# Strassen products for the two full token tiles of a decoder step's projections

## The chip, the core and the metric

The kernel runs on one core of a Trainium2 chip. The metric is device time in microseconds. The engines in the text are TensorE (PE; PEld is its loading of weights), VectorE (DVE), ScalarE (ACT), GpSimd (POOL) and SyncE (SP), which issues most DMAs. Each engine works through its own program in order; engines wait for one another by semaphores. All data are float32; each product of the program leaves two matmul records in the trace.

## The reference, cut to what matters

One layer of a decoder for 256 prompt tokens and 64 sample tokens (8 sequences of 8), width 2048. What the change touches are the three projections:

```python
kv = jnp.einsum("bmd,dc->bmc", rms_norm(mem, g_mem), w_mem_kv)      # 256 x 2048 @ 2048 x 1024
z = jnp.einsum("bsd,dc->bsc", rms_norm(x, g_mix), w_in)              # 320 x 2048 @ 2048 x 4608
h = x + jnp.einsum("bsc,cd->bsd", mixed, w_out)                      # 320 x 2048 @ 2048 x 2048
```

Between the second and the third stand a gated MLP over chunks, a dilated window attention of 16 heads (for prompt and samples) and an attention into 256 memory tokens; keys, queries and the MLP's v are normalised first. Behind the third stand a router and a mixture of 32 experts.

## The kernel before, in words

**Chunks, quarters, units.** A projection's output is made in chunks of 512 columns: two of memory keys and values, nine of z, four of the output. The contraction runs over 16 blocks of 128, in four quarters of four. The weights of one quarter (1 MB) are one load, number i: 0 to 7 memory, 8 to 43 z, 44 to 59 output. For z and output there are three token tiles, of 128, 128 and 64 rows. A unit is one tile with one quarter: four products of 512 columns for a full tile (L529), four pairs of 256 columns for the small tile (L532). A chunk of z is twelve units, and the 108 units of z are the steps s = 0 to 107 that the engines' programs count: s % 3 is the tile, s // 12 the chunk.

**What goes on beside the units.** After unit s, PE does what tables name for step s: transposes of normalised chunks (`turn`, at `TURN_AT`), prompt heads in pairs (`PAIR_AT`: scores, two steps later the transposes of the shares, three steps later the values), eight sample groups of seven steps from `START` on (`qk` three times, `turn_s`, `pv`, then `fold`), four memory heads (`MHEAD_AT`), the memory attention of the samples and the gate. VectorE and ScalarE run the same loop over s: VectorE softens scores and takes maxima (`soften`, `head_max`), shares (`head_share`), copies out, and the norms: `squares_of` at the steps of `NORM_AT`, `normalise` one step later, with a power on GpSimd between (L1539). ScalarE does exponentials, copies transposes back and evicts z (`evict`, L982), one tile in each of a chunk's last three steps. PE's `turn` waits for `normed`, `turn_s` for `sexp`, `pv` for `spt_ready`.

**Start.** PE does quarters 0 to 3, then five products for the bias table (L553), quarters 4 to 7, then s = 0. VectorE scales the memory, copies the table, scales x in four quarters (L1148) and enters its loop over s with the norm of the memory keys; PE needs it after step 3.

**Weights.** A ring of four slots; load 12 + j is issued when unit 3j + 2 is done.

**Output and experts.** Four chunks of twelve units; the gate's results are transposed between the first units (`gate_turn`). VectorE adds each tile to the residual (L1384) and scales it. Eight pieces of the experts' weights, 2 MB each, are loaded ahead: four during the output, three at its end, the last once the routing is known; then a ring of eight.

## Time and profile before

| | |
|---|---|
| three runs, median | 1206.12 us (1206.07 to 1208.24) |
| the profiled execution, its own time | 1208.52 us |
| its span | 1206.7 us |
| mean clock granted to PE | 0.973 |
| PE busy | 1102.0 us, 91% |
| VectorE busy | 347.6 us, 29% |
| ScalarE busy | 206.9 us, 17% |
| DMA | 385.36 MB, mean 319 GB/s |

How to read it: the profile is one execution. Busy is the time in which an engine worked on records; a record of PE holds its pipeline too, so records overlap, and the spacing of their starts tells the pace. Idle time in brackets stands before the row, with the engine and line that ended it. A 1.00 of PEclk is 2.4 GHz, 0.50 is 1.2 GHz. Steps are found by counting units.

### The profile page before, as it was taken

What the parts mean: (1) busy time and instruction counts of PE and PEld (TensorE: products, weight loads), DVE (VectorE), ACT (ScalarE), POOL (GpSimd) and SP (SyncE); (2) the same over time, 40 slices, a digit from 0 to 9 for tenths busy, and PEclk for the clock granted to TensorE, in tenths of its full rate; (3) what the DMA queues carried; (4) which work ended last, traced back from release to release, by engine and by line L of the source; (5) the groups of instructions that cost most, each with busy time, mean ns of one, the idle gap of its engine ahead of it and who ended that gap; (6) DMA issues with size and microseconds to landing.
All of it is one profiled execution on the core that took longest, in us unless ns stands there. A gap on an engine that the chain in (4) does not pass through costs nothing.

```text
span 1206.7 us, 15618 instructions
## 1 busy us (share of the span) xinstructions
PE 1102.0 (91%) x6519; PEld 468.6 (39%) x6519; DVE 347.6 (29%) x704; ACT 206.9 (17%) x424; POOL 39.8 (3%) x38
## 2 busy tenths in 40 slices
PE   8999999999999999999999996899879788887885
PEld 3344444554444544554444442333223222222222
DVE  2222012341311352330101115344233424233323
ACT  1300101221112231511001023211111111111010
POOL 0111010010100000010000000000000000000000
PEclk9899999999999999999999997999999999999998
DMA  9997236888999979642864135999999999999994
GB/s 326 337 345 305 101 132 267 343 321 342 355 363 374 366 282 375 270 162 95 330 247 174 70 133 213 427 427 426 427 428 427 429 428 428 427 427 426 426 426 165
DMA packets 38678, 385.36 MB, mean 319 GB/s; under 512 B 4815, under 2 KB 7503, under 8 KB 10159
## 3 DMA queue, kind: packets, MB, share of 16 engines
q1 hardware_dynamic: 36048, 376.87, 78.0%
q0 software_dynamic: 1568, 5.62, 1.6%
q10 hardware_dynamic: 1008, 2.10, 0.5%
q8 instruction: 41, 0.67, 0.2%
q14 instruction: 13, 0.11, 0.0%
HBM read 376.67 MB, written 7.90 MB: 319 GB/s over the span
## 4 chain that ended last, share of the span: by engine, by line
PE 73%; DMA 18%; DVE 5%; ACT 2%; issue 1%; POOL 1%; ACTq 0%; DVEq 0%; SPq 0%; POOLq 0%
PE ps L529 31%; DMA arena<-w_gu 14%; PE ps L532 7%; PE ps L922 5%; PE ps L892 5%; PE ps L875 4%; PE ps L694 4%; PE ps L906 3%; PE ps L661 3%; DMA arena<-w_dn 3%; DMA arena<-mem_t 2%; PE ps L899 1%; PE ps L927 1%; PE ps L677 1%; DVE stat L1261 1%
## 5 line engine op out<-in xcount | busy, mean ns | idle before, releaser
L529 PE MATMUL ps<-arena 128*128 128x512 f32 x944 | 427.9, 602 | 0.8 <-DVE arena L1138 0.5
L529 PEld LDWEIGHTS ps<-arena 128*128 128x128 f32 x944 | 173.3, 191 | 209.2 <-issue 206.4
L892 PE MATMUL ps<-arena,cst 128*32 128x512 f32 x1024 | 127.7, 632 | 39.6 <-DMA arena<-w_gu 38.6
L875 PE MATMUL ps<-arena 128*32 128x512 f32 (+1 forms) x768 | 96.2, 615 | 6.5 <-DVE arena L1464 6.5
L532 PE MATMUL ps<-arena 128*64 128x256 f32 x832 | 101.3, 385 | 0.0
L906 PE MATMUL ps<-arena,cst 128*32 128x512 f32 x512 | 68.3, 654 | 21.4 <-DVE cst L1491 20.1
L892 PEld LDWEIGHTS ps<-arena,cst 128*32 128x32 f32 x1024 | 33.0, 115 | 129.3 <-issue 87.2
L1489 DVE STREAM_TRANSPOSE cst<-ps 128x512 f32<-128x512 f32 x31 | 22.2, 717 | 191.8 <-PE ps L875 191.8
L532 PEld LDWEIGHTS ps<-arena 128*64 128x64 f32 x832 | 55.1, 136 | 46.4 <-issue 22.3
L922 PE MATMUL ps<-arena 128*128 128x512 f32 x128 | 58.5, 611 | 9.6 <-ACT arena L1118 9.6
L1507 DVE COPY arena<-ps 32x512 f32<-32x512 f32 x64 | 44.2, 691 | 52.8 <-PE ps L906 51.8
L1110 ACT COPY arena<-ps 128x512 f32<-128x512 f32 x32 | 18.7, 585 | 203.0 <-PE ps L892 203.0
L875 PEld LDWEIGHTS ps<-arena 128*32 128x32 f32 (+1 forms) x768 | 22.9, 113 | 77.2 <-issue 77.2
L1115 ACT COPY arena<-ps 32x512 f32<-32x512 f32 x64 | 36.8, 575 | 84.1 <-PE ps L906 83.3
L1514 DVE TENSOR_TENSOR arena<-ps,arena 128x512 f32<-128x512 f32 x64 | 44.3, 692 | 22.8 <-PE ps L922 22.8
L1384 DVE TENSOR_TENSOR arena<-ps,arena 128x512 f32<-128x512 f32 (+1 forms) x16 | 8.9, 557 | 125.7 <-PE ps L529 123.3
L694 PE MATMUL ps<-arena 128*32 128x256 f32 (+1 forms) x704 | 44.0, 383 | 0.1
L1539 POOL TENSOR_TENSOR stat<-stat,nhalf 128x24 f32<-128x24 f32 (+4 forms) x9 | 25.0, 2779 | 546.4 <-DVE stat L1171 347.4
L899 PEld LDWEIGHTS ps<-gv,arena 128*128 128x128 f32 x256 | 31.0, 191 | 27.6 <-issue 26.0
L661 PE MATMUL ps<-arena 128*32 128x512 f32 (+1 forms) x384 | 39.3, 527 | 0.7 <-issue 0.7
L922 PEld LDWEIGHTS ps<-arena 128*128 128x128 f32 x128 | 24.3, 195 | 38.3 <-issue 27.6
L982 ACT ACTIVATE arena<-ps,stat 128x512 f32<-128x512 f32 (+1 forms) x36 | 20.8, 577 | 95.3 <-PE ps L529 84.6
(236 smaller groups left out, 741.6 us busy)
## 6 DMA issues: line engine op xcount, KB each, us to landing
arena<-w_gu SPq DMA_DIRECT2D x64, 2048.0 KB, 32.4
arena<-w_dn SPq DMA_DIRECT2D x32, 2048.0 KB, 31.2
arena<-w_proj SPq DMA_DIRECT2D x43, 1024.0 KB, 8.0
arena<-kc SPq DMA_DIRECT2D x16, 2048.0 KB, 7.7
arena<-vc SPq DMA_DIRECT2D x16, 2048.0 KB, 8.9
arena<-w_o SPq DMA_DIRECT2D x16, 1024.0 KB, 4.8
arena<-kc SPq DMA_DIRECT2D x8, 1024.0 KB, 8.1
arena<-vc SPq DMA_DIRECT2D x8, 1024.0 KB, 9.2
```

What stands on the lines that cost most here:

```text
L529: last = mm(ps[:, bank + t, :], src[:, kt, r0:r0 + m], wring[:, i % QTR, k, :], start=start, stop=stop)
L532: last = mm(ps[64 * j:64 * j + 64, bank + t, 0:256], src[:, kt, r0:r0 + m], wring[:, i % QTR, k, 256 * j:256 * j + 256], start=start, stop ...
L661: last = mm(ps[32 * g:32 * g + 32, 6, 0:w], qpad[:, e * 128 + 32 * g:e * 128 + 32 * g + 32], kp[j][:, e, :], start=half == 0, stop=half == 1)
L694: last = mm(ps[32 * g:32 * g + 32, 7, 0:256], pt_s[0:w, t, 32 * g:32 * g + 32], v, start=t == 0, stop=t == VT)
L875: last = mm(ps[32 * j:32 * j + 32, 1, :], pm[0:m, t, 32 * s:32 * s + 32], n2[0:m, t, 512 * j:512 * j + 512], start=t == 0, stop=t == 2)
L892: last = mm(ps[g:g + 32, 0, :], xgT[:, s % 2, kt, :], gate_up[(3 * s + h) % RING][:, k, :], start=kt < 4, stop=kt >= KT - 4)
L899: last = mm(ps[:, 2, 32 * f:32 * f + 32], part[:, 128 * f:128 * f + 128], sel, start=True, stop=True)
L906: last = mm(ps[32 * g:32 * g + 32, 3, :], actT[:, j, :], down[(3 * s + 2) % RING][:, j, 512 * g:512 * g + 512], start=j == 0, stop=j == 1)
L922: mm(ps[:, 4 + n, :], pwT[:, t * P:(t + 1) * P], y4[:, 512 * n:512 * n + 512], start=True, stop=True).then_inc(comb_mm, 1)
L1115: copy(y4[32 * b:32 * b + 32, 512 * g:512 * g + 512], ps[32 * g:32 * g + 32, 3, :]).then_inc(ye_copied, 1)
L1507: V.tensor_copy(y4[32 * b:32 * b + 32, 512 * g:512 * g + 512], ps[32 * g:32 * g + 32, 3, :]).then_inc(ye_copied, 1)
L1514: V.tensor_tensor(hh, ps[:, 4 + n, :], hh, ALU.add).then_inc(added[t], 1)
```

## The change

For the two full tiles of the memory values, of all nine chunks of z and of the first three output chunks, a quarter's work is cut in blocks: token tiles 0 and 1, contraction blocks in pairs (even, odd), output columns in halves of 256. The eight block products become seven (P1 to P7, Winograd's form). Unit t = 0 becomes the plain unit: P1, P2, P3, with weights as loaded. Unit t = 1 becomes the mixed unit: P5, P7, P6, P4, with mixtures of weights. The small tile stays, in another bank. Memory keys and the last output chunk stay as they are.

VectorE makes four mixtures of weights for each such quarter (`mix_weights`, one set of four buffers, refilled as PE's `mix_used` frees them), four mixtures of tokens for each quarter of the memory, of x and of the attention's output (`mix_tokens`), and per chunk, after the last quarter, sums of the products (`add_products`, `add_fourth`); ScalarE first copies P1 into the output (`first_product`), then scales or applies Gelu in place (`evict`, now whole at a chunk's last step). Since the product regions fill banks 0 to 2 and half of 7, the attention's banks are fewer: pairs are four steps apart, memory heads two, and a pair's scores wait for the last pair's output. The weight ring has three slots; loads are issued under number 11 + j at the same point. Expert pieces 3 and 4 are issued later (after output units 36 and 45, instead of 24 and 42).

```diff
-        W_RING = KT * COLS
-        A_W, A_KV = 0, W_RING
+        A_W, A_T = 0, SLOTS_W * K4 * COLS
+        A_KV = A_T + 4 * 2 * HALF
...
+SLOTS_W = 3
+HALF = COLS // 2
-GATE_AT = 100
-PAIR_AT = (38, 41, 44, 47, 74, 77, 80, 83)
-MHEAD_AT = (92, 93, 94, 95)
+GATE_AT = 101
+PAIR_AT = (37, 41, 45, 49, 71, 75, 79, 83)
+MHEAD_AT = (92, 94, 96, 98)
...
+        def regions(v):
+            r = 6 if v in (0, 11) else 0
+            return r, r + 1, r + 2, 14, r + 3, r + 4, r + 5
...
+            def product(v, j, left, right, first, opens, final):
+                for a in range(2):
+                    last = mm(psum[:, regions(v)[j - 1]], left[a], right[:, a], start=first and opens and a == 0,
+                              stop=final and a == 1, skip_group_check=True)
+                return last
+
+            def plain_products(i, v, src, kq, mix, first, final):
+                b11, _, b21, b22 = w_blocks(i)
+                pe.wait_ge(w_loaded[i % SLOTS_W], w_count(i))
+                pairs = [(kq * K4 + 2 * a, kq * K4 + 2 * a + 1, kq * K4 // 2 + a) for a in range(2)]
+                if first and 2 <= v <= 10:
+                    pe.wait_ge(products_added, 4 * (v - 1) + 1)
+                product(v, 1, [src[:, e, tokens[0]] for e, _, _ in pairs], b11, first, True, final)
+                product(v, 2, [src[:, o, tokens[0]] for _, o, _ in pairs], b21, first, False, final)
+                if first and 2 <= v <= 10:
+                    pe.wait_ge(products_added, 4 * (v - 1) + 3)
+                product(v, 3, [mix[3][:, n] for _, _, n in pairs], b22, first, True, final).then_inc(unit_done, 1)
+
+            def mixed_products(i, v, src, kq, mix, first, final):
+                m = 4 * (i - 4)
+                pairs = [(kq * K4 + 2 * a + 1, kq * K4 // 2 + a) for a in range(2)]
+                pe.wait_ge(w_mixed, m + 1)
+                product(v, 5, [mix[0][:, n] for _, n in pairs], wmix[:, 0], first, False, final).then_inc(mix_used, 1)
+                pe.wait_ge(w_mixed, m + 2)
+                product(v, 7, [mix[2][:, n] for _, n in pairs], wmix[:, 2], first, True, final).then_inc(mix_used, 1)
+                pe.wait_ge(w_mixed, m + 3)
+                product(v, 6, [mix[1][:, n] for _, n in pairs], wmix[:, 1], first, False, final).then_inc(mix_used, 1)
+                pe.wait_ge(w_mixed, m + 4)
+                if first and 2 <= v <= 10:
+                    pe.wait_ge(z_ready, 4 + 3 * (v - 1))
+                elif first and v:
+                    pe.wait_ge(products_added, 4) if v == 1 else pe.wait_ge(h_ready, 3 * (v - 10))
+                product(v, 4, [src[:, o, tokens[1]] for o, _ in pairs], wmix[:, 3], first, True, final).then_inc(unit_done, 1)
...
-                unit(2 * QTR + s // 3, 0, t, xT, q, q == 0, q == QTR - 1)
+                if t == 0:
+                    plain_products(2 * QTR + s // 3, 1 + ch, xT, q, x_mix, q == 0, q == QTR - 1)
+                elif t == 1:
+                    mixed_products(2 * QTR + s // 3, 1 + ch, xT, q, x_mix, q == 0, q == QTR - 1)
+                else:
+                    small_unit(2 * QTR + s // 3, 7, HALF, xT, q, q == 0, q == QTR - 1)
...
+            def first_product(v, last_unit, out):
+                act.wait_ge(unit_done, last_unit)
+                r = regions(v)[0]
+                copy(out[:, 0:4:3], psum[:, r:r + 1].to_broadcast([P, 2, HALF])).then_inc(first_copied, 1)
...
+            def mix_tokens(src, mix, q, ready):
+                v = src[:, q * K4:(q + 1) * K4].rearrange("p (a b) n -> p a b n", b=2)
+                a11, a12, a21, a22 = v[:, :, 0, tokens[0]], v[:, :, 1, tokens[0]], v[:, :, 0, tokens[1]], v[:, :, 1, tokens[1]]
+                s1, s2, s3, s4 = (m[:, q * K4 // 2:(q + 1) * K4 // 2] for m in mix)
+                link(V.tensor_tensor(s1, a21, a22, ALU.add))
+                V.tensor_tensor(s2, s1, a11, ALU.subtract)
+                link(V.tensor_tensor(s3, a11, a21, ALU.subtract))
+                V.tensor_tensor(s4, a12, s2, ALU.subtract).then_inc(ready, 1)
+
+            def mix_weights(i):
+                m, u = 4 * (i - 4), 3 * (i - 5)
+                b11, b12, b21, b22 = w_blocks(i)
+                dve.wait_ge(w_loaded[i % SLOTS_W], w_count(i))
+                if m:
+                    dve.wait_ge(mix_used, u + 1)
+                V.tensor_tensor(wmix[:, 0], b12, b11, ALU.subtract).then_inc(w_mixed, 1)
...
+                V.tensor_tensor(wmix[:, 3], b21, wmix[:, 1], ALU.subtract).then_inc(w_mixed, 1)
+
+            def add_products(v, out):
+                r = regions(v)
+                dve.wait_ge(first_copied, v + 1)
+                dve.wait_ge(mix_used, 12 * v + 12)
+                V.tensor_tensor(out[:, 0:4:3], out[:, 0:4:3], psum[:, r[1]:r[5] + 1:r[5] - r[1]], ALU.add).then_inc(products_added, 1)
...
+            def add_fourth(v, out):
+                dve.wait_ge(products_added, 4 * v + 3)
+                dve.wait_ge(unit_done, mixed_unit(4 * v + 7) + (v > 0))
...
+                dve.wait_ge(xt_scaled, q + 1)
+                mix_tokens(xT, x_mix, q, x_mixed)
+                if q == 0:
+                    add_products(0, quarters(mv))
+                    add_fourth(0, quarters(mv))
+                    mix_weights(8)
...
+                if s % 12 == 10:
+                    add_products(1 + s // 12, quarters(z[:, HOME[s // 12], 0:2]))
+                if s % 12 == 11:
+                    add_fourth(1 + s // 12, quarters(z[:, HOME[s // 12], 0:2]))
...
+                if s % 3 == 1:
+                    mix_weights(9 + s // 3)
...
-                    weights(12 + s // 3)
+                    weights(11 + s // 3)
```

**VectorE at the start.** Before, the last scaling of x stands right ahead of the norm of the memory keys (L1169 to L1191), and then the next chunk's norm:

```order
L1148 TENSOR_TENSOR arena<-arena,cst 128x1280 [waits s_xt3]
L1169 TENSOR_TENSOR arena<-arena 128x1024 [waits z_ready,s_cst]
L1170 TENSOR_REDUCE stat<-arena 128x8 [waits dv]
L1171 TENSOR_SCALAR stat<-stat 128x8 [waits dv]
L1183 TENSOR_TENSOR arena<-arena,stat 128x512 [waits rs_ready,s_gv]
L1183 TENSOR_TENSOR arena<-arena,stat 128x512
L1191 TENSOR_TENSOR arena<-arena,gv 128x512 [waits dv]
L1191 TENSOR_TENSOR arena<-arena,gv 128x512
L1169 TENSOR_TENSOR arena<-arena 128x1536 [waits z_ready,po]
```

Now (L1319 scales, L1261 to L1264 mix tokens, L1346 to L1368 are the norm, L1273 is the first mixture of weights 9); ahead of these rows stand, in this order, the scaling and mixing of quarter 0, the memory's sums, the mixtures of weights 8, and scaling and mixing of quarters 1 and 2:

```order
L1261 TENSOR_TENSOR arena<-arena 128x256 [waits xt_scaled]
L1262 TENSOR_TENSOR arena<-arena 128x256 [waits dv]
L1263 TENSOR_TENSOR arena<-arena 128x2x128
L1264 TENSOR_TENSOR arena<-arena 128x256 [waits dv]
L1346 TENSOR_TENSOR arena<-arena 128x1024 [waits z_ready,s_cst]
L1347 TENSOR_REDUCE stat<-arena 128x8 [waits dv]
L1348 TENSOR_SCALAR stat<-stat 128x8 [waits dv]
L1360 TENSOR_TENSOR arena<-arena,stat 128x512 [waits rs_ready,s_gv]
L1360 TENSOR_TENSOR arena<-arena,stat 128x512
L1368 TENSOR_TENSOR arena<-arena,gv 128x512 [waits dv]
L1368 TENSOR_TENSOR arena<-arena,gv 128x512
L1273 TENSOR_TENSOR arena<-arena 128x512 [waits mix_used,w_loaded0]
```

The norm of the memory keys moved behind token mixtures and sums, and mixture 9 behind the norm.

**VectorE from chunk 0 to chunk 1.** Before, nothing stands between one norm and the next but the eviction that it waits for:

```order
L1169 TENSOR_TENSOR arena<-arena 128x1536 [waits z_ready,po]
L1170 TENSOR_REDUCE stat<-arena 128x24 [waits dv]
L1171 TENSOR_SCALAR stat<-stat 128x24 [waits dv]
L1183 TENSOR_TENSOR arena<-arena,stat 128x512 [waits rs_ready]
L1183 TENSOR_TENSOR arena<-arena,stat 128x512 x2
L1191 TENSOR_TENSOR arena<-arena,gv 128x512 [waits dv]
L1191 TENSOR_TENSOR arena<-arena,gv 128x512 x2
```

Now (L1280, L1284: the last mixtures of weights 12; L1302: the fourth sum; L1273: mixture 13):

```order
L1280 TENSOR_TENSOR arena<-arena 128x512 [waits w_mixed,mix_used]
L1284 TENSOR_TENSOR arena<-arena 128x512 [waits w_mixed,unit_done]
L1302 TENSOR_TENSOR arena<-arena,ps 128x256 [waits unit_done,products_added]
L1346 TENSOR_TENSOR arena<-arena 128x1536 [waits z_ready,po]
L1347 TENSOR_REDUCE stat<-arena 128x24 [waits dv]
L1348 TENSOR_SCALAR stat<-stat 128x24 [waits dv]
L1360 TENSOR_TENSOR arena<-arena,stat 128x512 [waits rs_ready]
L1360 TENSOR_TENSOR arena<-arena,stat 128x512 x2
L1368 TENSOR_TENSOR arena<-arena,gv 128x512 [waits dv]
L1368 TENSOR_TENSOR arena<-arena,gv 128x512 x2
L1273 TENSOR_TENSOR arena<-arena 128x512 [waits mix_used,w_loaded1]
```

The fourth sum, which the eviction needs, stands behind the mixtures of the next quarter, and the mixtures after it behind the norm.

**PE at step 3.** Before (L532 small tile of step 2, L529 steps 3 and 4, L579 the key's transposes):

```order
L532 MATMUL ps<-arena 64x256 [waits w_loaded0,z_ready]
L532 MATMUL ps<-arena 64x256 x7
L529 MATMUL ps<-arena 128x512 [waits w_loaded1,xt_scaled]
L529 MATMUL ps<-arena 128x512 x3
L579 MATMUL ps<-cst,arena 128x128 [waits z_ready,normed]
L579 MATMUL ps<-cst,arena 128x128
L529 MATMUL ps<-arena 128x512 [waits w_loaded1]
L529 MATMUL ps<-arena 128x512 x3
```

Now (L575 small tile, L583 products, L665 transposes):

```order
L575 MATMUL ps<-arena 64x256 [waits w_loaded2]
L575 MATMUL ps<-arena 64x256 x7
L583 MATMUL ps<-arena 128x256 [waits w_loaded0,x_mixed]
L583 MATMUL ps<-arena 128x256 x5
L665 MATMUL ps<-cst,arena 128x128 [waits z_ready,normed]
L665 MATMUL ps<-cst,arena 128x128
L583 MATMUL ps<-arena 128x256 [waits w_mixed]
L583 MATMUL ps<-arena 128x256
```

The transposes stay where they were; the products around them are six and eight halves instead of four and four wholes, and the mixed ones wait for VectorE.

## Rows read from the trace of the kernel before

**Rows 1.** Page: chain of waits by engine; groups, columns as the page names them.

```profile
PE 73%; DMA 18%; DVE 5%; ACT 2%; issue 1%; POOL 1%; ACTq 0%; DVEq 0%; SPq 0%; POOLq 0%
...
L529 PE MATMUL ps<-arena 128*128 128x512 f32 x944 | 427.9, 602 | 0.8 <-DVE arena L1138 0.5
...
L532 PE MATMUL ps<-arena 128*64 128x256 f32 x832 | 101.3, 385 | 0.0
```

**Rows 2.** Windows: us, busy of five engines, clock, DMA share, GB/s; experts' start.

```profile
735.00:740.00 5.00, 4.37 (x24) 0.84 (x24) 0.86 (x4) 0.00 (x0) 0.00 (x0) 0.64 0.00 0
...
745.00:750.00 5.00, 4.36 (x43) 1.69 (x36) 0.94 (x2) 1.74 (x3) 0.00 (x0) 1.00 0.98 416
```

**Rows 3.** Timeline, PE, output stage: start us, us, engine, line, form, records.

```profile
599.30 7.13 PE L529 MATMUL ps<-arena 128*128 128x512 f32 x16
606.36 1.95 PE L532 MATMUL ps<-arena 128*64 128x256 f32 x16
```

**Rows 4.** Timeline, PE, attention: products of 256 columns, products of 128.

```profile
525.28 0.60 PE L644 MATMUL ps<-arena 128*128 128x256 f32 x2
...
525.71 0.59 PE L645 MATMUL ps<-arena 128*128 128x256 f32 x2
...
246.58 1.50 PE L600 MATMUL ps<-cst,arena 128*128 128x128 f32 x12
```

**Rows 5.** Groups by form, VectorE; and one row of its timeline.

```profile
L1191 DVE TENSOR_TENSOR arena<-arena,gv 128x512 f32<-128x512 f32 x20 | 12.7, 687 | 0.2
...
L1148 DVE TENSOR_TENSOR arena<-arena,cst 128x1280 f32<-128x1280 f32 x4 | 6.0, 1492 | 7.9 <-DMA arena<-x_t 7.8
...
9.01 0.42 DVE L1134 TENSOR_TENSOR arena<-arena,cst 128x256 f32<-128x256 f32 x1 [0.57 <-DMA arena<-mem_t]
```

**Rows 6.** Timeline, PE and VectorE, first 85 us.

```profile
41.05 36.87 PE L529 MATMUL ps<-arena 128*128 128x512 f32 x80
...
83.27 0.38 PE L579 MATMUL ps<-cst,arena 128*128 128x128 f32 x2
...
71.88 1.23 DVE L1169 TENSOR_TENSOR arena<-arena 128x1024 f32<-128x1024 f32 x1 [5.08 <-ACT arena L965]
...
77.76 1.29 DVE L1191 TENSOR_TENSOR arena<-arena,gv 128x512 f32<-128x512 f32 x2
```

**Rows 7.** Timeline, ScalarE, VectorE and PE, from chunk 0 to 1.

```profile
107.51 0.95 ACT L982 ACTIVATE arena<-ps,stat 64x256 f32<-64x256 f32 x2 [1.20 <-PE ps L532]
...
108.56 1.76 DVE L1169 TENSOR_TENSOR arena<-arena 128x1536 f32<-128x1536 f32 x1 [29.51 <-ACT arena L982]
...
118.57 1.89 DVE L1191 TENSOR_TENSOR arena<-arena,gv 128x512 f32<-128x512 f32 x3
...
120.52 0.71 PE L577 MATMUL ps<-cst,arena 128*128 128x128 f32 x4 [0.49 <-DVE arena L1191]
```

**Rows 8.** Timeline, VectorE and PE, attention, samples 0 and 2.

```profile
199.55 0.29 DVE L1203 SCALAR_TENSOR_TENSOR arena<-ps,arena 128x128 f32<-128x128 f32 x1 [2.00 <-PE ps L592]
...
202.72 1.55 DVE L1261 TENSOR_REDUCE stat<-arena 128x1 f32<-128x1344 f32 x1
...
205.87 0.66 PE L677 MATMUL ps<-cst,arena 128*128 128x128 f32 x4 [1.50 <-ACT arena L1014]
...
286.21 0.66 PE L677 MATMUL ps<-cst,arena 128*128 128x128 f32 x4 [2.16 <-ACT arena L1014]
...
286.71 3.60 PE L529 MATMUL ps<-arena 128*128 128x512 f32 x8
```

**Rows 9.** Windows of 1 us, PEclk is the third number from the end.

```profile
38.00:39.00 1.00, 1.00 (x3) 0.11 (x2) 0.74 (x2) 0.00 (x0) 0.00 (x0) 0.91 0.97 401
...
45.00:46.00 1.00, 1.00 (x3) 0.28 (x1) 0.00 (x0) 0.00 (x0) 0.00 (x0) 0.67 1.08 262
...
738.00:739.00 1.00, 1.00 (x12) 0.11 (x8) 0.00 (x0) 0.00 (x0) 0.00 (x0) 0.72 0.00 0
```

**Rows 10.** Line L356, the loads of weights: time to landing.

```profile
DMA to landing us min/median/max: 4.6/6.6/24.8
```

More of the change, by code:

```diff
@@ L380, in _ @@
                     sp.dma_start(xst[m:2 * m, n % 2], x_rows[r0:r0 + m, :]).then_inc(s_xst[n % 2], 16)
[L381 to L383 removed]
+            x_tile(0)
+            x_tile(1)
+            sp.wait_ge(unit_done, 8)
+            weights(6)
             for q in range(QTR):
@@ L471, in piece @@
                     sp.dma_start(down[u % RING], w_dn[e]).then_inc(ring_loaded[u % RING], 16)
-            for o in range(12):
+            for o in range(13):
                 sp.wait_ge(unit_done, UNITS_M + UNITS_X + 3 * (o + 1))
-                weights(48 + o)
-                if o in (1, 3, 5, 7):
-                    piece(o // 2, o // 6)
-            sp.wait_ge(unit_done, UNITS_M + UNITS_X + 42)
+                weights(47 + o)
+                if o in (1, 3, 5):
+                    piece(o // 2, 0)
+                if o == 11:
+                    piece(3, 1)
+            sp.wait_ge(unit_done, UNITS_M + UNITS_X + 45)
             piece(4, 1)
@@ L526, in unit @@
                     kt = kq * K4 + k
-                    start, stop = first and k == 0, final and k == K4 - 1
-                    if m == P:
-                        last = mm(ps[:, bank + t, :], src[:, kt, r0:r0 + m], wring[:, i % QTR, k, :], start=start, stop=stop)
-                    else:
-                        for j in range(2):
-                            last = mm(ps[64 * j:64 * j + 64, bank + t, 0:256], src[:, kt, r0:r0 + m],
-                                      wring[:, i % QTR, k, 256 * j:256 * j + 256], start=start, stop=stop)
@@ L534, in unit, with small_unit @@
-                last.then_inc(unit_done, 1)
+                    last = mm(ps[:, bank + t, :], src[:, kt, r0:r0 + m], wring[:, i % SLOTS_W, k, :],
+                              start=first and k == 0, stop=final and k == K4 - 1)
+                last.then_inc(unit_done, 1)
+            def small_unit(i, bank, col, src, kq, first, final):
+                pe.wait_ge(w_loaded[i % SLOTS_W], w_count(i))
+                for k in range(K4):
+                    kt = kq * K4 + k
+                    for j in range(2):
+                        last = mm(ps[64 * j:64 * j + 64, bank, col:col + HALF], src[:, kt, NPROMPT:NT],
+                                  wring[:, i % SLOTS_W, k, HALF * j:HALF * j + HALF],
+                                  start=first and k == 0 and bank != 7, stop=final and k == K4 - 1, skip_group_check=bank == 7)
+                last.then_inc(unit_done, 1)
@@ L830, in route_sums @@
                     kt = 4 * ch + k
-                    last = mm(ps[0:36, 7, a:b], wr[:, kt, :], n2T[:, ch % 2, k, a:b], start=kt == 0, stop=kt == KT - 1 and b == NT)
+                    last = mm(ps[0:36, 6, a:b], wr[:, kt, :], n2T[:, ch % 2, k, a:b], start=kt == 0, stop=kt == KT - 1 and b == NT)
                 return last
@@ L980, in evict @@
[L980 to L984 removed]
+                first_product(1 + ch, UNITS_M + 12 * ch + 10, quarters(z[:, HOME[ch], 0:2]))
             def turned(n):
@@ L1140, in _ @@
+            def add_fourth(v, out):
+                dve.wait_ge(products_added, 4 * v + 3)
+                dve.wait_ge(unit_done, mixed_unit(4 * v + 7) + (v > 0))
+                r = regions(v)
+                V.tensor_tensor(out[:, 2], out[:, 2], psum[:, r[3]], ALU.add).then_inc(products_added, 1)
+            for q in range(QTR):
+                dve.wait_ge(mem_scaled, K4 + q if q else K4)
+                mix_tokens(memT, mem_mix, q, mem_mixed)
+            mix_weights(4)
             for n in range(TABLE // 512):
@@ new lines, in _ @@
+            for ch in range(3):
+                for q in range(QTR):
+                    i = 2 * QTR + NCHUNK * QTR + ch * QTR + q
+                    if ch == 0 and q == 2:
+                        dve.wait_ge(gate_y, G)
+                        mix_tokens(yT, y_mix, 0, y_mixed)
+                    if q == QTR - 1:
+                        add_products(10 + ch, fresh)
+                    if ch < 2 or q < QTR - 1:
+                        mix_weights(i + 1)
+                add_fourth(10 + ch, fresh)
+                dve.wait_ge(x_again, 64)
+                dve.wait_ge(products_added, 4 * (11 + ch))
+                for t in range(2):
+                    hh = hres[:, t, ch * COLS:(ch + 1) * COLS]
+                    V.tensor_tensor(hh, hh, fresh[:, 2 * t:2 * t + 2].rearrange("p a n -> p (a n)"), ALU.add).then_inc(h_ready, 1)
+                dve.wait_ge(unit_done, UNITS_M + UNITS_X + 12 * ch + 12)
+                for j in range(2):
+                    hh = hres[0:64, 2, ch * COLS + HALF * j:ch * COLS + HALF * j + HALF]
+                    last = V.tensor_tensor(hh, ps[64 * j:64 * j + 64, 7, HALF:COLS], hh, ALU.add)
+                last.then_inc(h_ready, 1)
+                for t in range(3):
+                    scale_tile(ch, t)
@@ L1389, in _ @@
+            for t, (_, m) in enumerate(ROWS):
+                dve.wait_ge(unit_done, UNITS_M + UNITS_X + 36 + 9 + t + 1)
+                for j in range(P // m):
+                    w = COLS * m // P
+                    hh = hres[0:m, t, 3 * COLS + w * j:3 * COLS + w * j + w]
+                    last = V.tensor_tensor(hh, ps[m * j:m * j + m, 3 + t, 0:w], hh, ALU.add)
+                last.then_inc(h_ready, 1)
+                scale_tile(3, t)
             dve.wait_ge(sumsq, 5 + 12)
```

279 lines of the change are left out of this document (167 added, 112 removed).

## The prediction

> **What bounds the kernel now.** I read the chain of waits first, then the groups, then PE's timeline beside VectorE's, then the clock and the DMA in narrow windows. The chain lies on PE for 73% of the span, and its largest group is the projection product of L529: 427.9 us busy in 944 records, beside 101.3 us for the 64-row tile, L532 [rows 1]. So PE's own work sets the pace until the routing, near 735 us. From there the experts are bound by DMA: from 745 us the DMA engines are 0.98 busy at 416 GB/s, but in 735 to 740 us they move nothing [rows 2]: the pieces loaded ahead have all landed, and the ring waits for PE. So whatever the change does before the routing shifts the end one for one, and issuing pieces 3 and 4 later is hidden in that idle DMA; if this cover were gone, each late piece (2 MB at 416 GB/s) would cost 5 us. The question is the first 720 us.
>
> **What is removed.** In an undisturbed quarter the two full tiles take 599.30 to 606.36, 7.06 us: sixteen records of 512 columns at 0.43 and 0.18 of start; the third tile follows with 1.88 [rows 3]. Afterwards there are fourteen products of 256 columns, two records each. The nearest row: two records of 128x256 products behind full 128-column loads start at 525.28 and the next two at 525.71, 0.215 each, and loads are no limit, twelve load-and-product pairs of 128 columns taking 1.50 in all, 0.12 each [rows 4]. So 28 x 0.215 + 0.18 = 6.20: 0.86 saved in a quarter. All of it lies in the plain unit (12 records, 2.58 + 0.19, for 3.44 + 0.19); the mixed unit's 16 records cost the old 3.44. There are 4 + 36 + 12 = 52 such quarters: 44.7 us, the most that can be won.
>
> A rule speaks against this. The Trainium skill (TensorE: Matmul & The Clock Gate, section Back-to-back issue gap) says that in a stream of loads and products both set the spacing, and gives 81 ns at 128 columns against 131 ns at 512; read between these, an estimate, 256 columns would cost three quarters of 512, a quarter 9 us, and the kernel some 110 us more. The rows, 0.215 against 0.43, do not bear that out.
>
> **What is added.** VectorE gets four weight mixtures in each quarter, 512 elements each, 0.69 alone [rows 5], about 2.6 together (each next one 0.60 to 0.73 later); four token mixtures per quarter in three places, 256 elements, 0.42 [rows 5], 1.65 together; and per chunk three sums (2.2) and a fourth (0.45). In a quarter of 8 us there is room. But VectorE works in program order, and the mixed unit waits for it, so what counts is what is queued ahead of a mixture. I go through the program, writing T for the end of the last small unit of a chunk.
>
> **Start.** Products of quarters 4 to 7 run from 41.05 [rows 6], now 0.86 shorter each: they end 3.4 earlier. But the sums of that chunk stand on VectorE between the scaling of x's first quarter and the other three. They need the last mixed unit's P6, 0.86 before the chunk's end E. From there: sums 2.65, mixture 2.6, three times scaling (1.49 [rows 5]) and token mixtures, 3.2 each, 9.6, then the norm of the memory keys, which took 71.88 to 79.05, 7.2, GpSimd's part included [rows 6]: normed at E + 21.2. PE wants it in step 3, after plain, mixed, small and plain, at E + 10.8: it idles 10.4 us. Before, the transpose stood at 83.27, which is 12.3 after E, and normed was 4 us earlier [rows 6]. So +21.2 - 12.3 - 3.4 = +5.5. Two things could soften it only by a few tenths: weights and x are there earlier.
>
> The clock. After PE had little to do in the table stage it fell to half at 39 us and came back at 45.7, 4.6 us after the dense products began at 41.05; in the experts' start it came back at 738.6, 3.0 after work resumed [rows 6, 9]. So an idle of 10 us costs another half of 3 to 4.6, 1.5 to 2.3; I take 2. The stage makes **+7.5**; steps 6 and 9 give back 1.7.
>
> **Chunks 1 and 2.** Before, the small eviction begins at 107.51 (T + 0.1), squares at 108.56, normed at 120.46, 11.9 after the squares began, and PE waits 0.49 for its transposes [rows 7]. Now the fourth sum stands behind the next quarter's mixtures: P6 is at T - 2.75; sums 2.2, mixtures 2.6, fourth sum 0.45 bring T + 2.5, then two evictions, 0.7 and 0.95: squares at T + 4.3, normed at T + 16.2 instead of T + 13.1. PE is there at T + 10.8 instead of T + 12.6, and idles 5.4. That is +3.1 each, and a clock that falls for 0 to 2 (I take 1.5), less 1.7 for the two later plain units: **+5.8** for both.
>
> **Attention, steps 36 to 93.** PE waits here already, in eight places of 0.41 to 2.16 us, as at 205.87 and 286.21 [rows 8]: the sample's maximum (1.55), ScalarE's exponentials (to 205.85), then the transpose. I carried both engines' queues step by step with the durations of the rows. In step 39: from the end of a pair's scores VectorE has two heads' maxima (199.55 to 201.9), a soften (0.65), now the mixtures (2.6), the shares (1.6), soften and maximum (2.3), then the exponentials (1.6): 11.1, PE only 1.9 + 1.9 + 1.2 + 2.8 = 7.8: 3.4 idle instead of 1.5 [rows 8]. The same count, before -> after: step 46, 0.4 -> 1.4; 48, 0 -> 1.6 (ScalarE's eviction waits for the fourth sum, and head_turned behind it); 50, 0.7 -> 3.5 (pad_q stands behind maxima, mask and the norm's 3.8); 53, 2.2 -> 2.1; 60, 0.4 -> 1.7: +8.6 against ten plain units, -8.6. Steps 65 to 93: 69 and 76, 0.4 -> 1.5 each; 83, 1.4 -> 1.1; 84, 0 -> 3.5 (two heads' exponentials between the eviction and sample_turned); 90, 0.6: +6.0 against -8.6. Steps 94 to 107: 95, 97, 98 to 99 wait 2.1, 0.7, 1.9 behind sums and mixtures: +4.7 against four units, -3.4. Together **-1.3**. These waits are the least sure term: half of them hidden would be -10, three of them (39, 50, 84) with a falling clock +5.
>
> **Output.** Twelve quarters, -10.3. gate_turn(0) waits for the last eviction, T + 5.0 against T + 2.8: +2.2. The gate's order puts mixture 45 behind gate_tr: +0.9. Chunk changes: P4 waits for h_ready, P6 + 7.5, PE comes at P6 + 8: nothing, or 1. **-7.2**.
>
> **Three ring slots for four.** A load is issued five steps before VectorE needs it, 14 us at least without attention; landing took 4.6 to 24.8, 6.6 in the median [rows 10]. The long ones fall where PE would idle anyway: nothing; bound +5.
>
> **Sum.** +7.5 - 1.7 + 5.8 - 1.3 - 7.2 = +3.1, and I add 1 for clocks falling in long attention waits: +4. On the profiled execution's 1208.5 that is 1212.6; its time lies 2.4 above the median 1206.1, so I forecast **1210** for the median.
>
> **Rivals.** (a) VectorE keeps up in attention: the mixtures slip into its idle stretches and I count waits twice. The place is the queue ahead of the sample's maximum; it decides where that queue is no longer than PE's own work ahead of the transpose (7.8 us in step 39, 4.9 in 46, 5.9 in 60). Then none of the +19.3 of new waits appears: 1210 - 19 = 1191; half of it, 1200. For it: VectorE has idle stretches between these rows. Against: each of these waits is a chain in program order. (b) Slower by the clock: six waits of about 2 us and more (39, 50, 53, 84, 95 and the gate) each put it to half; at 1.8 each +11: 1221. For it: it fell in the table stage and came back late [rows 9]. Against: the waits before the change in attention are as long as 2.16 [rows 8], and PE's records behind them keep their 0.43. The Trainium skill says that gaps in which TensorE idles lower the clock, and that short waits between groups can do it too (TensorE: Matmul & The Clock Gate, sections HAM oscillation and A second HAM failure mode); by that rule this rival holds, and no row here shows it for waits so short. (c) The 256-column records go at the small tile's pace, 0.235 (1.88 for eight pairs [rows 3]): 52 x 28 x 0.02 = +29: 1239. (d) The change doesn't do what it says: the columns are saved, but every quarter goes at VectorE's pace; 2.6 against 8 us gives no row for it, and I leave it out.
>
> **Chances.** Forecast 0.56 (1204 to 1217), (a) 0.25 (1188 to 1204), (b) 0.15, (c) 0.04. A measurement of this kernel tells 0.2% (2.4 us) from no change. Below 1203.7: 0.25; within: 0.22, from the low half of the forecast's range; slower: 0.53. The range leaves out 1 in 10 on either side: 1196 to 1222.
>
> **What would show it.** In the new profile: a PE idle of some 10 us before the first key transposes, and two of about 5 before the transposes of chunks 1 and 2, ended by VectorE's norm line; half clock behind the first. PE records of 128x256 at 0.215 in the output stage. VectorE near 540 us busy (193 more). Waits for sexp, spt_ready and qpad_ready of 1.4 to 3.5 us. The forecast is wrong if PE runs through from step 0 to 35, or if the plain unit takes much over 2.8.

## The result, and the profile after

The changed kernel takes 1234.53 us (median of 4 runs, 1233.07 to 1235.69) against 1206.65 for the kernel before beside it; the ratio is 1.0221, 95% interval [1.0206, 1.0236]. I had forecast 1210 with a range of 1196 to 1222. The sign was right and the size was not: 2.2% slower, not 0.3%.

First the page of the changed kernel: the chain of waits by engine, then groups (line, engine, operation, out<-in, count | busy us, mean ns | idle before, and its releaser).

```profile
PE 64%; DMA 18%; DVE 10%; issue 3%; ACT 3%; POOL 1%; SPq 0%; DVEq 0%; ACTq 0%; POOLq 0%
...
L583 PE MATMUL ps<-arena 128*128 128x256 f32 x1456 | 351.8, 398 | 3.7 <-DMA arena<-w_o 2.8
...
L575 PE MATMUL ps<-arena 128*64 128x256 f32 x832 | 101.3, 385 | 0.0
L1273 DVE TENSOR_TENSOR arena<-arena 128x512 f32<-128x512 f32 x52 | 35.7, 687 | 76.9 <-PE ps L583 52.6
...
L565 PE MATMUL ps<-arena 128*128 128x512 f32 x112 | 49.7, 598 | 0.7 <-DMA arena<-w_proj 0.7
```

Against [rows 1], the chain has in part left PE for VectorE: PE 64% for 73%, DVE 10% for 5%. The 944 records of 512 columns are now 1456 of 256 and 112 of 512. The page has VectorE 529.3 us busy (347.6 before).

An undisturbed quarter of the output stage on PE's timeline (start us, us, engine, line, form, records), which answers to [rows 3]:

```profile
631.93 6.31 PE L583 MATMUL ps<-arena 128*128 128x256 f32 x28
638.17 1.95 PE L575 MATMUL ps<-arena 128*64 128x256 f32 x16
640.04 6.31 PE L583 MATMUL ps<-arena 128*128 128x256 f32 x28
```

The 28 records take 631.93 to 638.17, 6.24 us, where I had 6.20; a quarter takes 8.11 instead of 8.94. The saving is 0.83 a quarter, 43.2 in all: the change does what it says, and the products are as fast as [rows 4] had it.

So the time is lost in waits and behind them. PE's timeline at eight of the waits; the bracket is PE's idle time before the row, and what ended it:

```profile
89.58 0.69 PE L665 MATMUL ps<-cst,arena 128*128 128x128 f32 x2 [10.05 <-DVE arena L1368]
...
130.82 1.22 PE L663 MATMUL ps<-cst,arena 128*128 128x128 f32 x4 [5.19 <-DVE arena L1368]
...
220.90 1.12 PE L760 MATMUL ps<-cst,arena 128*128 128x128 f32 x4 [3.13 <-ACT arena L1126]
...
286.69 3.64 PE L744 MATMUL ps<-arena 128*32 128x512 f32 x16 [3.56 <-issue]
290.26 1.06 PE L784 MATMUL ps<-cst,arena 128*128 128x32 f32 x4
291.13 5.15 PE L583 MATMUL ps<-arena 128*128 128x256 f32 x12
...
469.25 3.05 PE L777 MATMUL ps<-arena 128*32 128x256 f32 x32 [2.69 <-ACT arena L1133]
...
556.81 1.08 PE L819 MATMUL ps<-cst,arena 128*128 128x32 f32 x8 [1.25 <-DVE arena L1478]
...
558.42 5.30 PE L583 MATMUL ps<-arena 128*128 128x256 f32 x16
...
591.36 0.64 PE L841 MATMUL ps<-cst,arena 128*128 128x128 f32 x3 [2.07 <-DVE arena L1491]
591.93 5.41 PE L583 MATMUL ps<-arena 128*128 128x256 f32 x16
...
620.82 9.29 PE L583 MATMUL ps<-arena 128*128 128x256 f32 x28 [2.82 <-DMA arena<-w_o]
```

The reader is to see two things. The waits stand where the prediction put them. And what follows a wait is slow: the plain unit at 291.13 takes 5.15 for 2.86 undisturbed, the mixed ones at 558.42 and 591.93 take 5.30 and 5.41 for 3.7, the quarter at 620.82 takes 9.29 for 6.31. Windows over the ten such stretches (span in us; length, PE busy with its records, granted clock, DMA share, GB/s):

```profile
89.58:94.80 5.22, 5.22 (x14) 0.53 0.98 417
130.82:135.80 4.98, 4.98 (x14) 0.54 0.00 0
174.03:179.80 5.77, 5.77 (x15) 0.50 0.34 115
220.90:224.90 4.00, 4.00 (x19) 0.59 0.88 360
286.69:295.60 8.91, 8.91 (x31) 0.50 0.68 255
309.26:312.90 3.64, 3.63 (x11) 0.53 0.74 293
469.90:473.80 3.90, 3.90 (x31) 0.56 0.26 59
558.80:563.00 4.20, 4.20 (x14) 0.61 0.01 4
592.90:596.90 4.00, 4.00 (x12) 0.59 0.00 0
620.82:627.00 6.18, 6.18 (x15) 0.51 1.01 426
```

PE is busy in all of them, and its granted clock is at the lower level, 1.2 GHz for 2.4 (0.50; the windows' ends catch some of the rest). Length times what the clock lacks of 1, summed over the rows, is 23.5 us of lost work. Nine of the ten falls come in or behind waits of 2.07 us or more; the fall at 558.7 has no longer wait near it than the 1.25 at 556.81. In the kernel before, the clock is at 1.00 from 46 to 724 us.

The shift of PE's steps against the kernel before, where they start in the two timelines:

| place | before | after | shift | forecast |
|---|---|---|---|---|
| first key transposes | 83.27 | 89.58 | +6.3 | +5.5 |
| transposes of chunk 1 | 120.52 | 130.82 | +10.3 | +8.9 |
| small unit of step 65 | 345.57 | 368.37 | +22.8 | +11.6 |
| mixed unit of step 94 | 499.78 | 520.47 | +20.7 | +9.0 |
| output stage | 561.30 | 586.44 | +25.1 | +10.3 |
| second output chunk | 599.30 | 631.93 | +32.6 | +10.0 |
| first gather of the experts | 735.59 | 761.63 | +26.0 | +3.1 |

From the gather on nothing is given back: the spans differ by 27.2.

### The profile page after: what moved, and what is told of

Its sections match the earlier page's. It is cut to its first block, busy times and chain, and to the rows that moved or that the text cites. A ratio compares the mean times of both kernels' runs of the same rounds, so it can differ in the third digit from the quotient of the medians.

```text
span 1233.9 us, 17375 instructions
## 1 busy us (share of the span) xinstructions
PE 1087.9 (88%) x7143; PEld 601.8 (49%) x7143; DVE 529.3 (43%) x1012; ACT 209.0 (17%) x433; POOL 40.4 (3%) x38
## 4 chain that ended last, share of the span: by engine, by line
PE 64%; DMA 18%; DVE 10%; issue 3%; ACT 3%; POOL 1%; SPq 0%; DVEq 0%; ACTq 0%; POOLq 0%
PE ps L583 21%; DMA arena<-w_gu 14%; PE ps L575 6%; PE ps L990 6%; PE ps L973 5%; PE ps L1020 5%; PE ps L1004 3%; PE ps L777 3%; DMA arena<-w_proj 3%; PE ps L565 3%; PE ps L744 3%; PE ps L997 2%; DMA arena<-w_o 1%; PE ps L1025 1%; PE ps L760 1%
## 5 line engine op out<-in xcount | busy, mean ns | idle before, releaser
L583 PE MATMUL ps<-arena 128*128 128x256 f32 x1456 | 351.8, 398 | 3.7 <-DMA arena<-w_o 2.8
L583 PEld LDWEIGHTS ps<-arena 128*128 128x128 f32 x1456 | 283.8, 199 | 59.8 <-issue 17.6
L973 PE MATMUL ps<-arena 128*32 128x512 f32 (+1 forms) x768 | 98.0, 625 | 6.5 <-DVE arena L1680 6.5
L575 PE MATMUL ps<-arena 128*64 128x256 f32 x832 | 101.3, 385 | 0.0
L1004 PE MATMUL ps<-arena,cst 128*32 128x512 f32 x512 | 65.8, 634 | 20.7 <-DVE cst L1707 20.7
L575 PEld LDWEIGHTS ps<-arena 128*64 128x64 f32 x832 | 55.1, 136 | 38.3 <-issue 14.8
L1273 DVE TENSOR_TENSOR arena<-arena 128x512 f32<-128x512 f32 x52 | 35.7, 687 | 76.9 <-PE ps L583 52.6
L1020 PE MATMUL ps<-arena 128*128 128x512 f32 x128 | 57.0, 598 | 9.6 <-ACT arena L1233 9.6
L565 PE MATMUL ps<-arena 128*128 128x512 f32 x112 | 49.7, 598 | 0.7 <-DMA arena<-w_proj 0.7
L744 PE MATMUL ps<-arena 128*32 128x512 f32 (+1 forms) x384 | 41.1, 546 | 3.6 <-issue 3.6
L1020 PEld LDWEIGHTS ps<-arena 128*128 128x128 f32 x128 | 23.7, 190 | 37.5 <-issue 26.8
```

What stands on the lines that cost most here:

```text
L565: last = mm(ps[:, bank + t, :], src[:, kt, r0:r0 + m], wring[:, i % SLOTS_W, k, :], start=first and k == 0, stop=final and k == K4 - 1)
L575: last = mm(ps[64 * j:64 * j + 64, bank, col:col + HALF], src[:, kt, NPROMPT:NT], wring[:, i % SLOTS_W, k, HALF * j:HALF * j + HALF], star ...
L583: last = mm(psum[:, regions(v)[j - 1]], left[a], right[:, a], start=first and opens and a == 0, stop=final and a == 1, skip_group_check=True)
L744: last = mm(ps[32 * g:32 * g + 32, 6, 0:w], qpad[:, e * 128 + 32 * g:e * 128 + 32 * g + 32], kp[j][:, e, :], start=half == 0, stop=half == 1)
L973: last = mm(ps[32 * j:32 * j + 32, 1, :], pm[0:m, t, 32 * s:32 * s + 32], n2[0:m, t, 512 * j:512 * j + 512], start=t == 0, stop=t == 2)
L1004: last = mm(ps[32 * g:32 * g + 32, 3, :], actT[:, j, :], down[(3 * s + 2) % RING][:, j, 512 * g:512 * g + 512], start=j == 0, stop=j == 1)
```

## The experiments

The theory: the waits cost what I counted, and the clock that falls behind them costs some 18 us more than I counted. Rivals: VectorE's pace is the bound, and PE would have waited anyway; the ring slots; the sums at chunk ends, not the mixtures.

**PE kept busy in its waits.** The edit in the transposes, three places; alike ahead of twelve other waits (the expectation speaks of eleven in all; the edit has fifteen):

```diff
+            def warm(bank, n):
+                for _ in range(n):
+                    mm(ps[:, bank, :], ident, c("mmask"), start=True, stop=True)
             def turn(n):
                 kind, w = n // 4, n % 4
+                warm(5, {0: 22, 4: 11, 8: 11}.get(n, 0))
                 pe.wait_ge(normed, (1, 2, 3, 4, 5, 6)[kind])
```

> The changed kernel with products of 512 columns whose result nobody reads, put on TensorE just ahead of the eleven waits behind which its clock fell or that lay close to such a fall (22 before the first key transposes, 11 before those of chunks 1 and 2, 1 to 7 elsewhere, 0.43 us each, fewer than the wait is long). The waits stay; TensorE is not idle in them. Theory clock (what I left out of the sum is the clock): behind ten waits TensorE ran 4 to 9 us at half clock, 25 us of work lost in all; without the falls 1234.5 - 25 = about 1210 (1207 to 1214), and no half clock between 50 and 740 us. Rival queue (VectorE sets the pace, and TensorE only waits where it would have been slow): what the clock gives back the next wait takes; the waits grow, and the time stays above 1225.

Measured: 1240.85 (1.0273 [1.0256, 1.029]). The trial was mis-sized, as its timeline shows:

```profile
79.87 19.05 PE L648 MATMUL ps<-cst 128*128 128x512 f32 x44
```

22 products are 44 records of 0.43, 19 us in a wait of 10. Over all places the dummies filled some 32 us more than the waits. Yet the clock is at 1.00 from 50 to 740 us, and 1234.5 + 32 - 23.5 is 1243. So it was run again with half as many (11, 6, 6 and 1 to 4).

> The dummy products again, with half as many at every place: each turned out as two records of 0.43 us, so that the first trial filled 46 us of waits with 78 us of products, and its 1240.9 is what 1234.5 + 32 - 25 gives. Theory clock: TensorE is busy for most of each wait, never longer; the clock stays at 1.00 after 50 us, the waits end when they did, and 25 us of work are not lost: 1209 to 1213. Rival queue: the waits grow by what the clock gives back, 1225 or more.

Measured: 1215.8 (1.0061 [1.0038, 1.0084]; ten runs from 1210.9 to 1220.9), somewhat above the 1209 to 1213 that I expected. The profiled execution, one of the faster ones, has a span of 1211.0, 22.9 less than the changed kernel's, and its clock is 1.00 from 44 to 730 us. The pages give PE's clock in 40 equal slices of the span (9 is 90% or more of full speed), first the changed kernel, then this one:

```profile
PEclk9889889998999999999989997999999999999998
...
PEclk9999999999999999999999997999999999989998
```

The dummies add work and take none away, and by the medians 19 us of 23.5 come back: the clock is the larger part of the miss, and the rival by which VectorE's pace would take back what the clock gives did not come. The scatter of these ten runs I can't explain.

**The late load.** In the changed kernel, SyncE's queue (issue us, duration, line, destination<-source, count) at the end of the first output quarter:

```profile
603.91 1.33 SPq L498 DMA_DIRECT2D arena<-x_rows  x3
605.29 0.64 SPq L499 DMA_DIRECT2D arena<-gffn_d  x1
605.97 0.47 SPq L500 DMA_DIRECT2D gv<-mst_d  x1
606.48 3.77 SPq L385 DMA_DIRECT2D arena<-w_o  x2
```

With four slots this load had been issued a quarter earlier; with three it stands behind 3.5 MB of residual rows and gain.

```diff
+            sp.wait_ge(unit_done, UNITS_M + UNITS_X + 3)
+            weights(47)
             sp.wait_ge(gate_y, G)
...
-                weights(47 + o)
+                if o:
+                    weights(47 + o)
```

> The changed kernel with one load moved: the weights of the fourth output quarter are issued as soon as the first output quarter is multiplied, ahead of the residual rows and the gain (3.5 MB), not behind them. Theory slots (my zero for three ring slots was wrong by this one place): the wait of 2.82 us for w_o goes, and with it 6.1 us of half clock, 3.05 of work: 1234.5 - 5.9 = 1228.6. Rival: the residual rows come as much later and the wait moves to the sums that need them, or to the next load: 1233 to 1236.

Measured: 1230.25 (1.0185 [1.0165, 1.0205]), 4.3 less than the changed kernel, which was timed in another set of runs; the profiled span is 5.7 less. PE no longer waits for w_o, and the quarter that stood behind the wait takes its usual time:

```profile
618.55 6.31 PE L586 MATMUL ps<-arena 128*128 128x256 f32 x28
```

This bears out the theory that this one late load was the price of the third slot.

**The mixtures' price.** The first of the four mixtures; the other three are cut alike, and the buffers are set to zero at the start:

```diff
-                V.tensor_tensor(wmix[:, 0], b12, b11, ALU.subtract).then_inc(w_mixed, 1)
+                V.tensor_tensor(wmix[:, 0, :, 0:2], b12[:, :, 0:2], b11[:, :, 0:2], ALU.subtract).then_inc(w_mixed, 1)
```

> The changed kernel with all four weight mixtures of a quarter cut from 512 to 4 elements each; the products read what stands in the mixture buffers, so the projections are left out as far as their mixtures go. All waits on semaphores stay. Theory queue: the mixtures' 2.6 us in VectorE's queue cost what they were counted for: 2 off each of the waits before the transposes of the start and of chunks 1 and 2 (10.05 to 8, 5.2 to 3.2), 2 off steps 39, 50 and 84, 1 to 2 off the smaller ones: about 15 us, and the clock then falls in five places instead of ten, 10 more: 1210 (1205 to 1215). Rival (the sums of products and their evictions, not the mixtures, make the queue): three waits at chunk ends stay as they are, 1225 or more.

Measured: 1211.53 (1.0017 [0.9995, 1.004]). PE's waits by line (us in total, times, longest):

```profile
PE ps L665 <- DVE arena L1369: 11.5, 2, 8.2
PE ps L760 <- ACT arena L1126: 9.8, 7, 2.2
PE ps L583 <- DMA arena<-w_proj: 7.4, 2, 6.4
...
PE ps L744 <- issue: 3.6, 1, 3.6
PE ps L663 <- DVE arena L1369: 3.3, 1, 3.3
```

The three waits before transposes are 8.2, 3.3 and 3.3 as expected; that of step 50 (L744) stays at 3.6, since the queries' padding stands behind the norm and ahead of the mixture, so my expectation was wrong there. A new wait of 6.4 for weights appears in the start (0 to 2.6 there in the other runs). Together the nineteen waits are some 15 us shorter than in the changed kernel, and the clock falls six times and loses 13.5 us, for ten times and 23.5. The time is the expected one: without the mixtures' work 23 of the 28 us of loss are gone, directly or by the clock. It is not all that stands in the way: 43 us of products are saved, and the time is still no shorter than before the change.

**Transposes later, alone and with the mixtures.** Alone:

```diff
-TURN_AT = [3, 4, 5, 6, 15, 16, 17, 18, 27, 28, 29, 30, 61, 61, 62, 62, 63, 63, 64, 64, 88, 89, 90, 91]
+TURN_AT = [7, 8, 9, 10, 17, 18, 19, 20, 29, 30, 31, 32, 61, 61, 62, 62, 63, 63, 64, 64, 88, 89, 90, 91]
```

> The changed kernel with one move alone: the transposes of the memory keys at steps 7 to 10 and those of chunks 1 and 2 at 17 to 20 and 29 to 32; VectorE's order stays. Theory queue: the mixtures 9, 13 and 17 stand behind the norms on VectorE, so TensorE waits in the mixed units of steps 4, 16 and 28 as long as it did for the transposes, 10, 5 and 5, and the time stays within 3 of 1234.5; the kernel with the mixtures moved too owes its gain to both. Rival (the transposes alone were what waited): 1234.5 - 28 = 1206.

Measured: 1230.4 in one run, 4.1 below the changed kernel and just outside the 3 us expected, but far from the rival's 1206. The waits are there, in other places, before mixed units and ended by the mixture:

```profile
90.61 6.17 PE L583 MATMUL ps<-arena 128*128 128x256 f32 x16 [10.65 <-DVE arena L1273]
...
132.66 5.63 PE L583 MATMUL ps<-arena 128*128 128x256 f32 x16 [5.57 <-DVE arena L1273]
...
176.25 6.02 PE L583 MATMUL ps<-arena 128*128 128x256 f32 x16 [5.75 <-DVE arena L1273]
```

So moving who waits gains little as long as the same work stands ahead in VectorE's order. VectorE's order alone, with the transposes left in place, was not run. With both changed (the transposes one step later than above, at 8 to 11, 18 to 21 and 30 to 33, and the norm of chunk 3 at step 54 instead of 48):

```diff
-NORM_AT = (0, 12, 24, 48, 60, 84, 96)
+NORM_AT = (3, 12, 24, 54, 60, 84, 96)
...
+                if q == 1:
+                    mix_weights(9)
...
+                early = s % 3 == 1 and s - 1 in NORM_AT
+                if early:
+                    mix_weights(9 + s // 3)
```

> The changed kernel with other places for the norms and their transposes, and no work added or taken away: the key transposes of the memory at steps 8 to 11 (3 to 6 before), those of chunks 1 and 2 at 18 to 21 and 30 to 33 (15 to 18, 27 to 30); the norm of the memory keys behind all of x's scaling and mixtures 8 and 9; the norm of chunk 3 at step 54 (48); in a step with a norm, the mixture ahead of its second half. Theory order: the three long waits (10.05, 5.2, 5.1) go, with 8 us of work lost at half clock behind them, and of step 50's wait 2.5 and its 4.6 of clock: 1234.5 - 35 = 1200 (1195 to 1206). Rival (the mixtures are late instead): TensorE waits for mixtures 9, 13 and 17 in steps 4, 16 and 28 about as long as it did for the transposes: 1225 or more.

Measured: 1204.8 (0.9967 [0.9947, 0.9987]; ten runs from 1198.8 to 1210.1). The three waits are gone, and a new one stands in the start:

```profile
94.72 0.44 PE L665 MATMUL ps<-cst,arena 128*128 128x128 f32 x2
108.12 5.09 PE L583 MATMUL ps<-arena 128*128 128x256 f32 x12 [12.97 <-DMA arena<-w_proj]
```

PE, 11 us ahead now (step 9 began at 106.53 in the changed kernel), has run into the weights of step 9, which stand on SyncE behind 6.5 MB of keys and biases that the attention wants at 190 us. So these were moved behind step 11, with the late load and one mixture of the attention:

```diff
-            sp.wait_ge(tab_out, 16)
-            window_bias(0)
...
+                if s == 11:
+                    sp.wait_ge(tab_out, 16)
+                    window_bias(0)
...
+                if s in (14, 17, 20):
+                    keys(0, (s - 14) // 3)
```

> The other places for norms and transposes, with three more moves: the key and bias loads of the attention (6.5 MB) behind step 11 and not ahead of the weights of step 9, for which TensorE waited 13.0 us in that kernel; the load of the fourth output quarter ahead of the residual rows; the mixture of step 37 behind the sample's maximum in step 38. Theory: the wait of 13.0 goes and 2.3 of work at half clock behind it, of the wait for w_o 2.5, of step 39's wait 2.6: 1204.8 - 20 = 1185 (1181 to 1190). Rival (the DMA engines are full from 0 to 105 us, and what is moved only makes room for the next late weights): the wait shrinks by half at most, 1195 or more.

Measured: 1185.26 (0.9803 [0.9771, 0.9834]). The same instructions on the same engines, in other places, make the change 2% faster than the kernel before, where in the order it was given it is 2.2% slower.

**Two more of the same kind.** The next edit moves five rows within the queues of ScalarE and VectorE, such as

```diff
                     if s == at:
                         head_max(2 * p)
+                        if i == 2:
+                            soften(n, i)
                         head_max(2 * p + 1)
```

> The kernel of 1185 with five more moves, no work added or taken away: ScalarE copies the sample's transposes ahead of a chunk's eviction and of the heads' exponentials; in steps 45 and 75 VectorE softens the sample's scores between the two heads' maxima, in step 38 ahead of the shares; the mixture of the second output quarter stands ahead of the wait for the gate's transposes. Theory (each wait is one queue in program order, and shrinks by what is taken out from ahead of it): step 39 1.3 to 0.7, 46 and 76 1.5 to 0.3 each, 84 2.7 to 0.5, 48 1.0 to 0.3, the gate's mixture 0.9 to 0: 7.3 less, and 0 to 2 of clock: 1185 - 8 = 1177 (1174 to 1181). Rival (the shares and exponentials put back are wanted next): at most 3 less, 1182 to 1187.

Measured: 1180.04 (0.9768 [0.9751, 0.9784]). Steps 46 and 76 wait 0.46 for 1.48, the wait of step 84 is gone; against my expectation that of step 39 stayed at 1.25, and that of step 48 grew from 1.00 to 1.38. Then the dummy products again, where this kernel's clock still fell:

> The kernel of 1180 with one or two dummy products (0.86 us each) in each of seven waits of 1.25 to 2.23 us that were left in it, three of which its clock fell behind, at 272, 491 and 549 us. Theory clock: TensorE idles under 1 us at these places, the clock does not fall there, and the three times 1.4 to 1.9 us of lost work come back: 1180 - 5 = 1175 (1173 to 1178). Rival (the moment decides, and the clock falls at some other short wait): 1178 to 1182.

Measured: 1177.67 (0.9754 [0.9738, 0.977]). The clock is 1.00 from 46 to 694 us, and the first gather stands 5.9 us earlier in its profile (705.20 for 711.10), but that other profile is of the slowest of its six executions (1185.17). The medians differ by 2.4 only; what the clock cost in the runs without a profile isn't known, so this run fits the theory and does not settle it.

**Which waits lower the clock.** I had taken a wait of 2.16 us in the kernel before [rows 8], behind which the products keep their pace, as the sign that short waits are harmless. To try that apart from everything else, eight waits were put behind the quarters of the second and third output chunks, in the kernel before and in the changed one. GpSimd's part; PE waits for `stalled` behind each quarter:

```diff
+            for k, w in enumerate((11, 3, 16, 7, 20, 5, 13, 9)):
+                pool.wait_ge(unit_done, UNITS_M + UNITS_X + 15 + 3 * k)
+                g.tensor_tensor(stat[:, 200:200 + w], stat[:, 224:224 + w], nhalf[:, 0:w], ALU.pow).then_inc(stalled, 1)
```

> The kernel before with eight waits put into the second and third output chunks, one behind each quarter: GpSimd raises 11, 3, 16, 7, 20, 5, 13 and 9 columns to a power once the quarter is multiplied, and TensorE waits for it, some 2.2, 0.9, 3.0, 1.5, 3.7, 1.2, 2.5 and 1.9 us. Theory (an idle of 2 us or more in dense work lowers the clock, whatever the products): the clock falls behind four of the eight, 2 us of work lost each: 1206.1 + 17 + 8 = 1231. Rival (it was the products of 256 columns, lighter on the engine, that made the clock fall; products of 512 ride over such waits as they did over 2.16): no fall, 1223.

> The changed kernel with the same eight waits behind the same quarters. Theory: the clock falls behind the same four as in the kernel before: 1234.5 + 17 + 8 = 1260. Rival: it falls behind more of them, the short ones too, 1264 or more, while it does not in the kernel before.

> The changed kernel with the eight waits in the output chunks, word for word the kernel in which the clock fell behind 3.05 and 2.57 and not behind 3.68. Theory chance (between 2 and 4 us it is a matter of the moment whether the clock falls): the same waits, other falls, and a time 2 to 4 us off 1257.9. Rival (what TensorE did before decides it, the same in every run): the same two falls, 1257 to 1259.

Measured: 1225.98, 1257.89 and 1255.81, one run each. Two of the eight places in the kernel before, on PE's timeline, and the windows behind them (the third number from the end is the granted clock):

```profile
631.61 2.34 PE L831 MATMUL ps<-arena,cst 128*36 128x320 f32 x8 [3.05 <-POOL stat L1585]
...
657.21 8.83 PE L529 MATMUL ps<-arena 128*128 128x512 f32 x16 [3.68 <-POOL stat L1585]
...
631.60:636.00 4.40, 4.39 (x13) 1.88 (x14) 0.00 (x0) 0.00 (x0) 0.00 (x0) 1.00 0.24 101
657.20:661.00 3.80, 3.79 (x5) 1.65 (x6) 0.00 (x0) 0.00 (x0) 0.00 (x0) 0.55 0.13 50
```

and the same two places in the changed kernel:

```profile
665.82 4.03 PE L919 MATMUL ps<-arena,cst 128*36 128x320 f32 x8 [3.05 <-POOL stat L1801]
...
691.92 6.31 PE L583 MATMUL ps<-arena 128*128 128x256 f32 x28 [3.68 <-POOL stat L1801]
...
665.80:670.00 4.20, 4.18 (x9) 1.47 (x10) 0.00 (x0) 0.00 (x0) 0.00 (x0) 0.59 0.24 101
691.90:696.00 4.10, 4.08 (x19) 3.61 (x20) 0.25 (x1) 0.00 (x0) 0.00 (x0) 1.00 0.11 46
```

Before, the clock rides over 3.05 and falls behind 3.68; after, it is the other way round. All in all it fell behind one of the eight in the kernel before (3.68), behind two in the changed one (3.05, 2.57), and in the repeat behind these two and 2.29, again not behind 3.68. So the theory of my first two expectations, four falls each from 2 us on, is wrong, and so is the rival that only the products of 256 columns suffer. The repeat fits neither of its two answers cleanly: the same two falls and a third, in a time 2.1 us shorter. Neither the length of the wait nor the products before it sort these cases. What does stays open; whether it is the moment at which a wait falls was not tried apart.

## Why the prediction was wrong in size

Right, step by step:

- **Removed.** 0.86 a quarter forecast, 0.83 measured. Rival (c), the slower products, did not come (6.24 for 28 records, 0.223 each with the start of the quarter). Nor did the 110 us that I had estimated from the Trainium skill (TensorE: Matmul & The Clock Gate, section Back-to-back issue gap).
- **The nineteen waits.** Forecast and measured: step 3, 10.4 and 10.05; chunks 1 and 2, 5.4 and 5.19, 5.14; steps 39 to 60, 3.4, 1.4, 1.6, 3.5, 2.1, 1.7 and 3.13, 1.48, 1.00, 3.56, 2.23, 1.75; steps 69 to 90, 1.5, 1.5, 1.1, 3.5, 0.6 and 1.42, 1.48, 1.24, 2.69, 0.75; steps 95 to 99, 2.1, 0.7, 1.9 and 1.93, 0.77, 1.25; the gate, 2.2 and 0.9, and 2.07 and 0.86. Together 50.9 and 48.0. Queues carried in program order with the durations of [rows 5], [rows 7] and [rows 8] gave most to within 0.4; those of steps 48, 84 and 99 came 0.6, 0.8 and 0.65 shorter. Rival (a), VectorE keeping up, did not come.

Wrong:

- **The clock.** I had 2 behind the first wait, 1.5 behind each of the waits of chunks 1 and 2 (the +5.8 is twice 3.1 + 1.5 - 1.7) and 1 for the attention, 6.0 together; the rows above make 23.5. This is the step that failed. The three long waits make 7.6 for 5.0, the attention to step 99 11.2 for 1, the output 4.7 for nothing. It was at hand as rival (b), and I gave it 0.15 with six falls of 1.8; there were ten, of 1.6 to 4.5. The error was one of inference: a single wait of 2.16 without a fall [rows 8] was taken as a bound on what is harmless, where the runs show waits of 1.25 to 3.68 us that lowered the clock and others as long that did not (1.25 did at 556.81 in the changed kernel and did not at 557.27 in the one with the transposes moved alone). The Trainium skill (same page, section HAM oscillation) says that gaps in which TensorE idles lower the clock. The trace agrees in nine places (2.07 us at the gate the shortest), and the runs with waits put in show places where it does not (3.68 us).
- **Three ring slots.** Forecast nothing, bound 5; 2.82 of wait for w_o and 3.0 of the 23.5. I had taken the typical landing [rows 10] and not looked at what stands ahead in SyncE's queue at the end of the first output quarter.

The miss adds up: of 23.2 (27.2 measured on the spans, 4 forecast) the clock makes 17.5, the ring slot's wait 2.8, the saving 1.5; the other waits give 2.9 back. The table stage ends 0.7 later and the experts add 1.2 more; 2.4 I can't place.

## What to carry to other kernels

Where a change trades work on the bounding engine for work in another engine's queue, the price is set by what stands ahead in that queue at each hand-over: carry the queues in program order, and then try other orders before giving the change up (here 1234.5 and 1180.0 us with the same instructions). Price each new TensorE wait of 2 us or more with the half clock that may follow it, some 2 us on top (23.5 over ten falls here, one of them behind 1.25 us), and do not take one wait without a fall for safety. When a stage gets shorter, look next at its loads: one of the runs turned waits for VectorE into one of 13.0 us for weights that had been in time before.
